# Self-attention without the key tile that no query of the first token tile sees; memory rows turned in two halves; residual added by token tile

## The chip, the cores and the metric

The kernel runs on one core of a Trainium2 chip. The metric is the device time of one execution in microseconds. The engines are TensorE (PE, with its weight loads PEld), VectorE (DVE), ScalarE (ACT), GpSimd (POOL) and SyncE (SP, which issues most DMAs).

## What is computed

Two decoder layers, one behind the other, for 256 tokens of width 2048, all in float32. Cut to what matters here:

```python
# first layer: branch a (chunked attention, 8 heads of 128), b (recurrence), c (attention on 256 memory rows, 4 heads of 256)
h = rms_norm(x, norm_g); proj = h @ w_in
sc = q_a @ k_a.T * 128 ** -0.5 + bias(distance)   # a query sees the 64-token chunks up to its own
ya = softmax(sc) @ v_a * silu(z_a)
m = rms_norm(mem, mem_norm_g); mk, mv = split(m @ w_mem_kv)
yc = softmax(c_q @ mk.T / 16) @ mv * silu(z_c)
x = x + (sigmoid(ga) * (ya @ w_up_a) + sigmoid(gb) * (yb @ w_up_b) + sigmoid(gc) * (yc @ w_up_c)) @ w_o
# second layer: branch q (causal attention with a linear bias, 8 heads of 128), GLA (4 heads, chunks of 64), convolution
h = rms_norm(x, norm1_w_2); proj = h @ w_in_2
ya = softmax(q @ k.T * 128 ** -0.5 - slope * distance, causal) @ v
b = cumsum(log_a, in chunks); state = decay * state + (k * exp(b_last - b)).T @ v   # GLA, chunk by chunk
x = x + mixed @ w_out
x = x + (silu(h2 @ w_gate) * (h2 @ w_up)) @ w_down;  out = rms_norm(x, final_norm_w)
```

With two token tiles of 128, no query of the first tile sees a key of the second, in branch a as in branch q. In branch c every query sees every memory row.

## The kernel before

All weights pass through one stream of units of up to 128 x 1024 numbers, planned at build time (`plan_stream`). SP loads a unit into one of four ring slots (`w_raw`), ACT rounds it to a high part (`hi`, L586), DVE subtracts to get a low part (`lo`, L952), and PE multiplies high x high, high x low and low x high (L1461 to L1463 where tokens are the rows of the result, L1470 to L1472 where they are its columns). ACT and DVE work three units ahead of PE (`LEAD`). A unit of the kinds "wide" and "rows" is 24 matmuls of 256 or 12 of 512 columns; a "trio" unit of the convolution (phases V0 to V7) is 18 of 256.

The order on each engine is written out by hand. `filler` hands out the units of a phase, and the code of a stage calls `fill(k)` on PE, ACT and DVE alike between its own steps, so that units of the stream stand between small steps that wait on one another. An engine works strictly in that order; engines wait for one another by semaphores.

The stages that the change touches:

- **Attention** (`attention`; "a" beside the units of phase C, "c" beside gate_c, "q" beside L). Per head, PE multiplies queries by keys for both token tiles (L1589), DVE scales and adds the bias (L1094), takes the maximum over both tiles (L1098) and negates it, ACT takes exponentials and sums (L741), DVE divides (L1110), PE transposes the four 128 x 128 tiles (L1604), DVE copies them out of PSUM (L1116), and PE multiplies values by them (L1614). POOL makes the bias: for "a" from a table in DRAM (L538 to L545), for "q" from distances (L556 to L565). For both, the second key tile of the first token tile is computed and masked.
- **Memory rows.** Beside gate_a, the 256 memory rows are normed and scaled (L1291). When all 48 units of gate_a are done, PE turns them, eight batches of four transposes (L1561); DVE copies two batches into a quarter (L1309), ACT rounds the quarter (L855) into `y_hi` and `y_lo`, which gate_a's units read until their end, and DVE subtracts (`mem_low`, L1299). Then the units of phase mem run.
- **Residual.** Behind each of the last four blocks of o, o2 and ffn_down DVE adds 128 x 2 x 512 numbers to `xr` (L974), and ACT squares the sums by token tile and adds them up (`row_sums`, L675). Behind o, DVE and ACT make the root and DVE scales rows (L1023) before PE can turn them (L1518) for Q. Behind ffn_down, DVE scales the columns by the norm's weight (`scale_piece`, L1395, after each block), reduces (L1416), and the rows leave by four DMAs, head and tail for each token tile (L447).
- **GLA** (beside V0 to V7). DVE sums the logarithms in 16 scans (L1340) and signals once; ACT makes decays by head; PE makes products inside a chunk and turns keys (L1793, L1796), then three key-value products (L1806), the third into the bank of the first, behind a wait for the state that DVE has made of the first (L1367), then four value products (L1811) and `fill(4)`.

## Time and profile before

| | |
|---|---|
| median of 3 runs | 3062.17 us (3062.04 to 3062.95) |
| profiled execution | 3063.9 us |
| its span, first to last instruction | 3062.2 us |
| mean granted clock of TensorE | 0.997 |
| busy PE, DVE, ACT, POOL | 98%, 54%, 44%, 3% |
| read from HBM | 511 MB, 168 GB/s over the span |

The page divides the span into 40 equal slices; PE is at 9 tenths or more in all but the first and the last. "Busy" counts a matmul to its modelled end, and matmuls overlap, so pace is better read from the starts of successive records than from a mean duration. A wait is shown with the instruction that released it. Every matmul has a record of its weight load; an f32 matmul outside the stream has two of each.

### The profile page before, as it was taken

Reading aid. Unit: us, or ns where it says so; the run is one execution under the profiler, and the core shown is the slowest. Engines: PE = TensorE matmul, PEld = TensorE weight load, DVE = VectorE, ACT = ScalarE, POOL = GpSimd, SP = SyncE. Lnnn points to the kernel's source line nnn. Section 1 sums busy time; section 2 is a strip of 40 time slices with the busy share of each in tenths; the row PEclk is TensorE's granted clock in tenths of the full one; section 3 lists DMA queues with packets and bytes.
Section 4 is the critical chain, followed back from the end, with each engine's and each line's share of the span. In section 5 each row is a group of like instructions: output and inputs, shape, how many; then the busy total and the mean of one; then the engine's idle time right before and its main releaser. Section 6 shows DMA issues by size and latency. Waiting matters only on the chain.

```text
span 3062.2 us, 44497 instructions
## 1 busy us (share of the span) xinstructions
PE 3001.8 (98%) x19042; PEld 2565.0 (84%) x19042; DVE 1664.4 (54%) x1975; ACT 1343.1 (44%) x1556; POOL 77.7 (3%) x186
## 2 busy tenths in 40 slices
PE   7999999999999999999999999999999999999998
PEld 7998888878987988889988889888888888888886
DVE  5555555585665465554554456545555544444444
ACT  5344434454454454444444444444444444444433
POOL 4000000001000000000000000000000000000000
PEclk9999999999999999999999999999999999999999
DMA  6444444456565655556556645666556666666554
GB/s 194 118 118 119 119 122 119 124 168 192 165 204 159 193 161 177 185 160 185 170 167 185 180 134 157 191 186 187 193 184 185 179 190 180 185 186 199 186 190 147
DMA packets 355098, 516.32 MB, mean 169 GB/s; under 512 B 18224, under 2 KB 137156, under 8 KB 354132
## 3 DMA queue, kind: packets, MB, share of 16 engines
q1 hardware_dynamic: 354132, 510.27, 55.7%
q0 software_dynamic: 768, 3.20, 0.4%
q8 instruction: 150, 2.46, 0.3%
q14 instruction: 48, 0.39, 0.0%
HBM read 511.29 MB, written 2.11 MB: 168 GB/s over the span
## 4 chain that ended last, share of the span: by engine, by line
PE 92%; DVE 4%; ACT 1%; issue 1%; SPq 1%; DMA 0%; DVEq 0%; ACTq 0%
PE gp L1461 21%; PE gp L1463 21%; PE gp L1462 21%; PE gp L1470 8%; PE gp L1472 7%; PE gp L1471 7%; PE ps L1626 4%; DVE w_lo L952 1%; PE ps L1518 1%; PE ps L1589 1%; PE ps L1614 1%; ACT w_hi L586 0%; PE ps L1575 0%; DMA w_raw<-in_w_in 0%; DVE arena L946 0%
## 5 line engine op out<-in xcount | busy, mean ns | idle before, releaser
L952 DVE TENSOR_TENSOR w_lo<-w_raw,w_hi 128x1024 fp32r<-128x1024 f32 (+2 forms) x976 | 1168.5, 1203 | 1038.4 <-ACT w_hi L586 1036.2
L586 ACT ACTIVATE w_hi<-w_raw 128x1024 fp32r<-128x1024 f32 (+2 forms) x976 | 1010.4, 1040 | 1152.5 <-PE gp L1463 894.7
L1461 PE MATMUL gp<-w_hi,h_hi 128*128 128x512 f32 x1920 | 768.4, 400 | 0.5 <-DVE y_lo L1130 0.5
L1462 PE MATMUL gp<-w_hi,h_lo 128*128 128x512 f32 x1920 | 758.4, 395 | 0.0
L1463 PE MATMUL gp<-w_lo,h_hi 128*128 128x512 f32 x1920 | 758.1, 395 | 0.0
L1470 PE MATMUL gp<-h_hi,w_hi 128*128 128x256 f32 x2080 | 607.8, 292 | 7.7 <-DVE w_lo L952 4.7
L1472 PE MATMUL gp<-h_hi,w_lo 128*128 128x256 f32 x2080 | 581.4, 280 | 0.0
L1471 PE MATMUL gp<-h_lo,w_hi 128*128 128x256 f32 x2080 | 581.2, 279 | 0.0
L1463 PEld LDWEIGHTS gp<-w_lo,h_hi 128*128 128x128 f32 x1920 | 360.3, 188 | 87.8
L1461 PEld LDWEIGHTS gp<-w_hi,h_hi 128*128 128x128 f32 x1920 | 360.3, 188 | 87.4 <-DVE y_lo L1130 0.7
L1462 PEld LDWEIGHTS gp<-w_hi,h_lo 128*128 128x128 f32 x1920 | 360.5, 188 | 84.5
L1470 PEld LDWEIGHTS gp<-h_hi,w_hi 128*128 128x128 f32 x2080 | 391.1, 188 | 19.7 <-issue 5.5
L1471 PEld LDWEIGHTS gp<-h_lo,w_hi 128*128 128x128 f32 x2080 | 391.8, 188 | 1.2
L1472 PEld LDWEIGHTS gp<-h_hi,w_lo 128*128 128x128 f32 x2080 | 391.3, 188 | 0.0
L1461 PE MATMUL gp<-w_hi,y_hi 128*128 128x512 f32 x416 | 165.4, 398 | 0.0
L1463 PE MATMUL gp<-w_lo,y_hi 128*128 128x512 f32 x416 | 164.3, 395 | 0.0
L1462 PE MATMUL gp<-w_hi,y_lo 128*128 128x512 f32 x384 | 151.7, 395 | 0.0
L1626 PEld LDWEIGHTS ps<-arena 64*64 64x64 f32 x3072 | 109.6, 134 | 41.5 <-issue 12.5
L1626 PE MATMUL ps<-arena 64*64 64x32 f32 (+2 forms) x3072 | 133.5, 227 | 7.6 <-DVE arena L1169 3.7
L1461 PE MATMUL gp<-w_hi,f_hi 128*128 128x512 f32 x352 | 139.3, 396 | 0.0
L1462 PE MATMUL gp<-w_hi,f_lo 128*128 128x512 f32 x352 | 139.2, 395 | 0.0
L1463 PE MATMUL gp<-w_lo,f_hi 128*128 128x512 f32 x352 | 139.2, 395 | 0.0
(286 smaller groups left out, 1998.7 us busy)
## 6 DMA issues: line engine op xcount, KB each, us to landing
w_raw<-in_w_in SPq DMA_DIRECT2D x384, 512.0 KB, 3.8
w_raw<-in_w_ffn_gate SPq DMA_DIRECT2D x88, 512.0 KB, 4.4
w_raw<-in_w_ffn_up SPq DMA_DIRECT2D x88, 512.0 KB, 4.3
w_raw<-in_w_ffn_down SPq DMA_DIRECT2D x88, 512.0 KB, 3.7
w_raw<-in_w_in SPq DMA_DIRECT2D x136, 256.0 KB, 3.3
w_raw<-in_w_in SPq DMA_DIRECT2D x128, 192.0 KB, 2.9
w_raw<-in_w_mem_kv SPq DMA_DIRECT2D x32, 512.0 KB, 4.2
w_raw<-in_w_o SPq DMA_DIRECT2D x32, 512.0 KB, 4.2
```

Of the source, the lines that this page charges most:

```text
L586: act.activation(w_hi[:, slot, 0:size], w_raw[:, slot, 0:size], ACT.Copy).then_inc(sem("hi_done"), 1)
L952: dve.tensor_tensor(w_lo[:, slot, 0:size], w_raw[:, slot, 0:size], w_hi[:, slot, 0:size].bitcast(F32), ALU.subtract)\
L1461: pe.matmul(o, xh, wh, start=(k == 0), stop=False)
L1462: pe.matmul(o, xl, wh, start=False, stop=False)
L1463: ins = pe.matmul(o, xh, wl, start=False, stop=(k == last_k))
L1470: pe.matmul(o, wh, x_hi[k], start=(k == 0 and c % 2 == 0), stop=False, skip_group_check=True)
L1471: pe.matmul(o, wh, x_lo[k], start=False, stop=False, skip_group_check=True)
L1472: ins = pe.matmul(o, wl, x_hi[k], start=False, stop=(k == last_k), skip_group_check=True)
L1518: ins = pe.transpose(cross[e % 2][:, c * T + a * P:c * T + (a + 1) * P], src[:, a, c * P:(c + 1) * P], ident[:])
L1589: ins = pe.matmul(ps[:, 2 + g % 2, tt * T:(tt + 1) * T], q[:, h * dt + d, tt * P:(tt + 1) * P], k[:, h * dt + d, :], start=(d == 0), stop= ...
L1614: ins = pe.matmul(psB[:, d * T:(d + 1) * T], v[:, kt, at:at + P], att_pt[:, kt, :], start=(kt == 0), stop=(kt == 1))
L1626: ins = pe.matmul(out[hh], left[hh], right[hh], start=(i == 0), stop=(i == len(terms) - 1))
```

## The change

- `key_range` leaves out the first token tile's second key tile in attention a and q. Scores, bias and probabilities of the first tile move to the columns 128 to 255 of their row of 512, so that the 384 columns in use lie together. Scores of the first tile and the second value product take 128 columns instead of 256, transposes go from four to three, the copy from 512 to 384 columns; the maximum is taken in two reductions, one for each token tile, in attention c too.
- The memory rows: PE turns the first two batches before gate_a's unit 40 and the next two before unit 42, the last four behind unit 47. DVE copies in the same places; the subtraction for quarter 0 comes behind the drain of gate_a, that for quarter 1 behind the copies of quarter 2.
- Residual: DVE adds token tile by token tile, and ACT's squares wait for each by itself. At the end, columns 0 to 1535 are scaled by the norm's weight at the seventh unit of a later block; columns 1536 on are scaled into `f_t` ahead of the last reduction, multiplied by the root behind it, and stored from there.
- GLA: after the four scans of the first head DVE signals and does one unit, and then the other twelve. PE does the third key-value product behind the four value products and one unit.

The diff, cut to its core:

```diff
...
+def key_range(which, tt):
...
+    return slice(P, T) if which != "c" and tt == 0 else slice(0, T)
...
 TURN_AT = 1
+MEM_TURN_AT = 40
...
             sp.wait_ge(sem(f"out_{part}{a}"), 1)
-            sp.dma_start(out_rows[a][:, cols], xr[:, a, cols]).then_inc(sem("out_stored"), 16)
+            src = xr[:, a, cols] if part == "head" else f_t[:, 1, a * 512:(a + 1) * 512]
+            sp.dma_start(out_rows[a][:, cols], src).then_inc(sem("out_stored"), 16)
...
         pool.wait_ge(sem(f"hankel_landed{h % 2}"), 16 * (h // 2 + 1))
-        pool.tensor_copy(bias[:, 0, 0:P], hank[:, 0:P][:, ::-1])
-        pool.memset(bias[:, 0, P:T], MASKED)
+        pool.tensor_copy(bias[:, 0, P:T], hank[:, 0:P][:, ::-1])
...
-        link(pool.memset(bias[0:64, 0, 64:P], MASKED))
+        link(pool.memset(bias[0:64, 0, P + 64:T], MASKED))
...
     pool.dma_start(l_up[0:16, :], dram["gla_w_up_2"].rearrange("l r n -> (l r) n")).then_inc(sem("up_landed"), 16)
-    link(pool.iota(q_dist[:, :, :], pattern=[[-P, 2], [1, T]], base=0, channel_multiplier=-1,
-                   allow_small_or_imprecise_dtypes=True))
-    link(pool.affine_select(out=q_dist[:, :, :], in_=q_dist[:, :, :], compare_op=ALU.is_ge, fill=MASKED,
-                            base=0, pattern=[[P, 2], [-1, T]], channel_multiplier=1))
+    for tt in range(2):
+        keys = key_range("q", tt)
+        dist, n = q_dist[:, tt, keys], keys.stop - keys.start
+        link(pool.iota(dist, pattern=[[1, n]], base=-P * tt, channel_multiplier=-1,
+                       allow_small_or_imprecise_dtypes=True))
+        link(pool.affine_select(out=dist, in_=dist, compare_op=ALU.is_ge, fill=MASKED,
+                                base=P * tt, pattern=[[-1, n]], channel_multiplier=1))
+    flat = lambda v: v[:, :, :].rearrange("p a b -> p (a b)")[:, P:2 * T]
...
             pool.wait_ge(sem("scores_read"), h0 + h - 1)
-        pool.tensor_scalar(q_bias[h % 2][:, :, :], q_dist[:, :, :], 2.0 ** -(h + 1), None, ALU.mult)\
+        pool.tensor_scalar(flat(q_bias[h % 2]), flat(q_dist), 2.0 ** -(h + 1), None, ALU.mult)\
...
-        ready(j)
...
         for a in range(2):
+            ready(j, a)
...
+    def residual_ready(m, a):
+        if a == 0:
+            seen.need("row_half")
+        else:
+            wait_evacuated(act, m)
...
             if m >= m1:
-                row_sums(m - m1, sq, lambda j: wait_evacuated(act, m1 + j))
+                row_sums(m - m1, sq, lambda j, a: residual_ready(m1 + j, a))
...
                 for tt in range(2):
-                    k = 2 * (g % 2) + tt
-                    ins = act.activation(s[:, tt, :], s[:, tt, :], ACT.Exp, bias=small[:, k:k + 1],
+                    k, keys = 2 * (g % 2) + tt, key_range(which, tt)
+                    ins = act.activation(s[:, tt, keys], s[:, tt, keys], ACT.Exp, bias=small[:, k:k + 1],
...
         elif kind == "residual":
-            dve.tensor_tensor(piece(xr, a), piece(xr, a), halves(g), ALU.add).then_inc(done, 1)
+            for t in range(2):
+                cols = xr[:, t, 512 * a:512 * a + 512]
+                ins = dve.tensor_tensor(cols, cols, g[:, t * 512:(t + 1) * 512], ALU.add)
+                if t == 0:
+                    ins.then_inc(sem("row_half"), 1)
+            ins.then_inc(done, 1)
...
         scale = (dt * P) ** -0.5
+        seen_keys = slice(key_range(which, 0).start, 2 * T)
+        flat = lambda v: v[:, :, :].rearrange("p a b -> p (a b)")[:, seen_keys]
...
                 dve.wait_ge(sem("bias_ready"), g + 1 - (4 if which == "q" else 0))
-            dve.scalar_tensor_tensor(s[:, :, :].rearrange("p a b -> p (a b)"), ps[:, 2 + g % 2, :], scale,
-                                     biases[h % len(biases)][:, :, :].rearrange("p a b -> p (a b)"),
+            dve.scalar_tensor_tensor(flat(s), ps[:, 2 + g % 2, seen_keys], scale, flat(biases[h % len(biases)]),
...
             dve.wait_ge(sem("scores_read"), g + 1)
-            link(dve.tensor_reduce(small[:, 8 + k:10 + k], s[:, :, :], AX, ALU.max))
+            for tt in range(2):
+                ins = dve.tensor_reduce(small[:, 8 + k + tt:9 + k + tt], s[:, tt, key_range(which, tt)], AX, ALU.max)
+            link(ins)
...
             for tt in range(2):
-                ins = dve.tensor_scalar(s[:, tt, :], s[:, tt, :], small[:, 4 + k + tt:5 + k + tt], None, ALU.mult)
+                keys = key_range(which, tt)
+                ins = dve.tensor_scalar(s[:, tt, keys], s[:, tt, keys], small[:, 4 + k + tt:5 + k + tt], None, ALU.mult)
...
                 dve.wait_ge(sem("pv_done"), g)
-            dve.tensor_copy(att_pt[:, :, :].rearrange("p a b -> p (a b)"), psA).then_inc(sem("pt_copied"), 1)
+            turned = 2 * T - seen_keys.start
+            dve.tensor_copy(att_pt[:, :, :].rearrange("p a b -> p (a b)")[:, 0:turned], psA[:, 0:turned])\
+                .then_inc(sem("pt_copied"), 1)
...
         fill(1)
-    fill.drain()
+    fill(MEM_TURN_AT - 12)
...
     for q in range(4):
+        if q == 1:
+            fill(2)
+        if q == 2:
+            fill.drain()
         if q >= 2:
+            mem_low(q - 2)
...
             ins.then_inc(sem("turn_copied"), 1)
-        if q:
-            mem_low(q - 1)
+    mem_low(2)
...
                                      0.0, ALU.mult, ALU.add)
-    ins.then_inc(sem("gla_cs"), 1)
-    fill(4)
+        if c == 3:
+            ins.then_inc(sem("gla_cs"), 1)
+            fill(1)
+    fill(3)
...
                 cross_low(tiles4(f_lo, i), tiles4(f_hi, i))
-        if m == m1 + 1:
-            seen.need("gain_landed", 16)
-        if m > m1:
-            scale_piece(m - m1 - 1)
+            if m > m1 and n == first[m] + 6:
+                if m == m1 + 1:
+                    seen.need("gain_landed", 16)
+                scale_piece(m - m1 - 1)
+    wait_evacuated(dve, m1 + 3)
+    for a in range(2):
+        ins = dve.tensor_tensor(f_t[:, 1, a * 512:(a + 1) * 512], xr[:, a, 1536:D], gain[:, 1536:D], ALU.mult)
+    ins.then_inc(sem("rows_scaled"), 1)
...
     seen.need("root_final")
-    dve.wait_ge(sem("rows_scaled"), 3)
+    dve.wait_ge(sem("rows_scaled"), 4)
...
     for a in range(2):
-        dve.scalar_tensor_tensor(xr[:, a, 1536:D], xr[:, a, 1536:D], stat[:, 8 + a:9 + a], gain[:, 1536:D],
-                                 ALU.mult, ALU.mult).then_inc(sem(f"out_tail{a}"), 1)
+        dve.tensor_scalar(f_t[:, 1, a * 512:(a + 1) * 512], f_t[:, 1, a * 512:(a + 1) * 512], stat[:, 8 + a:9 + a],
+                          None, ALU.mult).then_inc(sem(f"out_tail{a}"), 1)
...
             for tt in range(2):
+                keys = key_range(which, tt)
                 for d in range(dt):
-                    ins = pe.matmul(ps[:, 2 + g % 2, tt * T:(tt + 1) * T], q[:, h * dt + d, tt * P:(tt + 1) * P],
-                                    k[:, h * dt + d, :], start=(d == 0), stop=(d == dt - 1))
+                    ins = pe.matmul(ps[:, 2 + g % 2, tt * T + keys.start:tt * T + keys.stop],
+                                    q[:, h * dt + d, tt * P:(tt + 1) * P], k[:, h * dt + d, 0:keys.stop - keys.start],
+                                    start=(d == 0), stop=(d == dt - 1))
...
+        turned = [(0, 0, 0), (0, 1, P), (1, 1, T)] if which != "c" else \
+            [(kt, tt, kt * T + tt * P) for tt in range(2) for kt in range(2)]
+        pt = att_pt[:, :, :].rearrange("p a b -> p (a b)")
...
                 pe.wait_ge(sem("pt_copied"), g)
-            for tt in range(2):
-                for kt in range(2):
-                    ins = pe.transpose(psA[:, kt * T + tt * P:kt * T + (tt + 1) * P],
-                                       att_s[g % 2][:, tt, kt * P:(kt + 1) * P], ident[:])
+            for kt, tt, at in turned:
+                key = key_range(which, tt).start + kt * P
+                ins = pe.transpose(psA[:, at:at + P], att_s[g % 2][:, tt, key:key + P], ident[:])
...
                     at = (h * dt + d) * P
-                    ins = pe.matmul(psB[:, d * T:(d + 1) * T], v[:, kt, at:at + P], att_pt[:, kt, :],
-                                    start=(kt == 0), stop=(kt == 1))
+                    t0 = P if kt and which != "c" else 0
+                    ins = pe.matmul(psB[:, d * T + t0:(d + 1) * T], v[:, kt, at:at + P], pt[:, kt * T:(kt + 1) * T - t0],
+                                    start=(kt == 0), stop=(kt == 1), skip_group_check=True)
...
     heads_norm(2, cq_sq, fill, 3)
-    fill.drain()
...
+    fill(MEM_TURN_AT - 8)
     pe.wait_ge(sem("mem_scaled"), 2)
-    turn([[mem_rows[a][:, t * P:(t + 1) * P] for t in (2 * g, 2 * g + 1) for a in range(2)] for g in range(8)])
+    mem_tiles = [[mem_rows[a][:, t * P:(t + 1) * P] for t in (2 * g, 2 * g + 1) for a in range(2)] for g in range(8)]
+    turn(mem_tiles[:2])
+    fill(2)
+    turn(mem_tiles[2:4])
+    fill.drain()
+    turn(mem_tiles[4:])
...
         pe.wait_ge(sem("gla_a_read"), h + 1)
-        for c in range(3):
+        def kv(c):
             half = slice(64 * (c % 2), 64 * (c % 2) + 64)
-            if c == 2:
-                pe.wait_ge(sem("gla_s"), 3 * h + 1)
...
+        kv(0)
+        kv(1)
...
                           start=(e == 0 and tt == 0), stop=(tt == 0), skip_group_check=True)
-        fill(4)
+        fill(1)
+        pe.wait_ge(sem("gla_s"), 3 * h + 1)
+        kv(2)
+        fill(3)
...
```

## Rows read from the trace of the kernel before

**Rows 1.** the page: busy us (share) xinstructions; chain that ended last, share by engine
```profile
PE 3001.8 (98%) x19042; PEld 2565.0 (84%) x19042; DVE 1664.4 (54%) x1975; ACT 1343.1 (44%) x1556; POOL 77.7 (3%) x186
...
PE 92%; DVE 4%; ACT 1%; issue 1%; SPq 1%; DMA 0%; DVEq 0%; ACTq 0%
```

**Rows 2.** waits of PE: waiting line <- releaser: us in total, times, longest
```profile
PE ps L1518 <- DVE arena L1023: 20.2, 3, 13.7
PE gp L1470 <- DVE w_lo L952: 4.7, 3, 2.8
PE ps L1561 <- DVE arena L1309: 3.8, 2, 2.5
...
PE ps L1806 <- DVE arena L1367: 2.2, 4, 0.6
```

**Rows 3.** stretches: length, busy of PE, PEld, DVE, ACT, POOL, granted clock, DMA, GB/s
```profile
982.70:986.10 3.40, 3.18 (x14) 2.58 (x15) 2.97 (x8) 1.45 (x2) 0.00 (x0) 0.50 0.01 4
...
1330.90:1334.30 3.40, 3.19 (x16) 2.79 (x14) 1.81 (x3) 1.19 (x2) 0.00 (x0) 0.50 0.00 0
...
1774.80:1779.10 4.30, 4.28 (x36) 4.28 (x36) 2.92 (x7) 4.26 (x5) 0.00 (x0) 1.00 0.65 177
...
1781.50:1788.20 6.70, 6.03 (x28) 6.03 (x29) 4.80 (x8) 2.19 (x4) 0.00 (x0) 0.50 0.75 209
```

**Rows 4.** groups of PE by line: count | busy us, mean ns | idle
```profile
L1614 PE MATMUL ps<-arena 128*128 128x256 f32 x96 | 24.0, 378 | 0.0
L1589 PE MATMUL ps<-arena 128*128 128x256 f32 x96 | 23.6, 380 | 1.1 <-ACT arena L644 1.1
```

**Rows 5.** timeline of weight loads: start, length, line, shape, count; with the next
```profile
734.61 1.72 PEld L1589 LDWEIGHTS ps<-arena 128*128 128x128 f32 x8
736.35 0.19 PEld L1470 LDWEIGHTS gp<-h_hi,w_hi 128*128 128x128 f32 x1
...
742.12 0.46 PEld L1604 LDWEIGHTS ps<-ident,arena 128*128 128x128 f32 x4
742.55 0.19 PEld L1470 LDWEIGHTS gp<-h_hi,w_hi 128*128 128x128 f32 x1
...
1791.94 0.97 PEld L1811 LDWEIGHTS ps<-arena 128*128 128x128 f32 x8 [0.33 <-issue]
1792.82 0.19 PEld L1470 LDWEIGHTS gp<-h_hi,w_hi 128*128 128x128 f32 x1
```

**Rows 6.** timeline of PE around the turns of the memory rows
```profile
979.22 1.03 PE L1561 MATMUL ps<-ident,arena 128*128 128x128 f32 x8
982.80 3.77 PE L1561 MATMUL ps<-ident,arena 128*128 128x128 f32 x16 [2.54 <-DVE arena L1309]
...
988.98 0.36 PE L1470 MATMUL gp<-y_hi,w_hi 128*128 128x256 f32 x1
```

**Rows 7.** timeline of DVE in the same stretch
```profile
980.73 1.22 DVE L972 TENSOR_TENSOR arena<-arena 128x1024 f32<-128x1024 f32 x1
981.87 1.65 DVE L1309 TENSOR_SCALAR arena<-ps,vec 128x256 f32<-128x256 f32 x4
...
985.60 1.22 DVE L1299 TENSOR_TENSOR mem_lo<-arena,y_hi 128x1024 fp32r<-128x1024 f32 x1
```

**Rows 8.** timeline of DVE at the start of the GLA stage
```profile
1778.24 3.02 DVE L1340 TENSOR_TENSOR_SCAN arena<-ones,arena 128x64 f32<-128x64 f32 x16
...
1784.97 0.42 DVE L1350 TENSOR_TENSOR arena<-arena 128x256 f32<-128x256 f32 x1
```

**Rows 9.** additions of DVE by line; the first square at o (timeline of ScalarE)
```profile
L974 DVE TENSOR_TENSOR xr<-xr,gp 128x1024 f32<-128x1024 f32 x12 | 14.6, 1220 | 13.7 <-PE gp L1463 13.7
...
L1395 DVE TENSOR_TENSOR xr<-xr,gain 128x512 f32<-128x512 f32 x6 | 3.9, 685 | 0.0
...
1327.06 0.63 ACT L675 ACTIVATE arena<-xr 128x512 f32<-128x512 f32 x1 [2.99 <-DVE xr L974]
```

**Rows 10.** timeline of DVE at the end: the last reduction
```profile
3053.42 0.16 DVE L1416 TENSOR_REDUCE stat<-stat 128x2 f32<-128x8 f32 x1 [0.20 <-ACT f_t L675]
```

More of the change, by code:

```diff
@@ L802, in _ @@
             for j in range(4):
-                row_sums(j, n_junk, lambda j: act.wait_ge(sem(f"x_landed{j}"), 16))
+                row_sums(j, n_junk, lambda j, a: act.wait_ge(sem(f"x_landed{j}"), 16))
             row_root()
@@ L924, in _ @@
                 if m >= m1:
-                    row_sums(m - m1, halves(f_t[:, 0, :]), lambda j: wait_evacuated(act, m1 + j))
+                    row_sums(m - m1, halves(f_t[:, 0, :]), lambda j, a: residual_ready(m1 + j, a))
             row_root()
@@ L1758, in _ @@
             heads_norm(2, cq_sq, fill, 3)
+            fill(MEM_TURN_AT - 8)
+            pe.wait_ge(sem("mem_scaled"), 2)
+            mem_tiles = [[mem_rows[a][:, t * P:(t + 1) * P] for t in (2 * g, 2 * g + 1) for a in range(2)] for g in range(8)]
+            turn(mem_tiles[:2])
+            fill(2)
+            turn(mem_tiles[2:4])
             fill.drain()
-            pe.wait_ge(sem("mem_scaled"), 2)
-            turn([[mem_rows[a][:, t * P:(t + 1) * P] for t in (2 * g, 2 * g + 1) for a in range(2)] for g in range(8)])
+            turn(mem_tiles[4:])
             run(unit, "mem")
```

## The prediction

> **What bounds the kernel now.** I read the page first: TensorE (PE) is busy for 98% of the span, and the chain that ended last runs through PE for 92% of it [rows 1]. So a change is worth what it takes off PE's queue, plus the PE waits that it ends. Second I read the list of PE's waits [rows 2]: they are few, and four of them lie where the change works: PE for the normalized rows ahead of a projection (L1518, 20.2 us in three places, of which I use the one at 1326 us), for w_lo (4.7 us), for copies of turned memory rows (L1561, 3.8 us) and for the states of the gated linear attention, GLA (L1806 on L1367, 2.2 us in four waits). Neither attention with eight heads shows up there on its own lines: inside them PE has no wait, and its instructions alone set the pace. Third I read the timelines of those four places, and last the granted clock in stretches: 1.00 nearly everywhere (2.4 GHz), but 0.50 (1.2 GHz) in three stretches, each behind a wait of PE [rows 3].
>
> **Part 1, attention a and q (16 heads).** Per head the change takes off: half of one score matmul (256 to 128 key columns), one of four transposes, half of one probability-value matmul. An f32 matmul stands in the trace as two records: 96 for 48 matmuls on each of the two lines [rows 4]. Eight records of 256 columns take from 734.61 to 736.35, 0.2175 us each; eight of 128 columns from 1791.94 to 1792.82, 0.110 each; four transposes from 742.12 to 742.55, 0.108 each [rows 5]. So the halves are real: per head 4 records x (0.2175 - 0.110) + 0.108 = 0.54 us, and 16 heads give 8.6 us. I take 8.4, because the first record of the 128-column group took longer than the rest. Bounds: 8.7 (records exactly halved, 0.109) and nothing (no saving). Beside it, VectorE (DVE) and ScalarE work on fewer columns, the maximum becomes two reductions instead of one, and GpSimd's distance table four instructions instead of two; all of that lies under matmul units, since PE waits for none of it now. Were that cover gone, the cost would be the second reduction, under 0.69 us a head (the price of the 512-column one is about that of the 512-column addition in [rows 9]). DMA issues are unchanged in number and order here.
>
> **Part 2, memory rows turned in two halves.** Now PE starts the 32 transposes at 979.22, when gate_a is through, and the first memory matmul at 988.98 [rows 6]: 9.76 us for work of 32 x 0.108 = 3.5. DVE paces it: the last merge until 981.95, then copies (four in 1.65) and splits (1.22) in turn [rows 7]. After the change 16 transposes stand among gate_a's last eight units and cost their own 16 x 0.108 = 1.7 us. Their added wait for mem_scaled is met long before. DVE waits there for each turn; behind it stand w_lo of the units after, which have three units of lead against 3.3 us of copies: covered. (36 matmuls of 256 columns take 4.3 us [rows 3], so a unit of 24 of them, or of 12 with 512 columns, takes 2.8, and three take 8.) ScalarE's rounding of the first two quarters still waits for the end of gate_a, since it writes over y_hi, but lies beside DVE's merge. What is left behind gate_a, on DVE: merge until 981.95, split of quarter 0 until 983.1, two copies until 983.9 (PE may turn tile 6), two more until 984.8 (tile 7), 0.43 for its four transposes, and PE starts the memory matmuls at about 985.3. New cost 985.3 - 979.2 + 1.7 = 7.8 against 9.76: 1.9 us, less some 0.2 for the drains, 1.7. The clock is at half from 982.7 to 986.1 now, mostly under transposes. If it falls as long after the last turn as now, 0.7 us of memory matmuls run at half: 0.4 us. I take 1.3. Bounds: 1.9, and 0 (a whole stretch of 3.4 us at half falls on memory matmuls, 1.7 us).
>
> **Part 3, start of the GLA stage.** DVE's 16 scans take 3.02 us from 1778.24 [rows 8], and w_lo for PE stands behind them (the longest wait in that row of [rows 2], 2.8 us). Now one unit follows four scans: 12 x 3.02/16 = 2.3 us earlier. But PE next waits for the decayed queries and keys, whose last instruction ends at 1785.39 [rows 8], behind all scans and four w_lo in both kernels. So PE is through its sixth unit at about 1782.1 and then waits until 1785.4, where it now gets through at about 1786.2 (w_lo at 1782.1, then a unit of 18 such matmuls, 2.1 us, doubled by the clock of 0.50 [rows 3]). What is late next takes most of the gain: I take 0.8 us. Bounds: 0 (the clock falls later, on what follows), and 1.8 (it doesn't fall, and what is lost at half rate from 1786.2 to 1788.2 comes back, 1.0 us).
>
> **Part 4, third key-value product moved.** PE waits four times, 2.2 us in all, for the state behind L1367 [rows 2]. After the change four other products and a unit (3.0 us) lie in between, far more than DVE's 0.5 us: 2.2 us gained. Instead DVE waits for that product, with w_lo of the fourth unit on behind it; PE has three units, 6.3 us, until it needs that, and DVE two instructions and one w_lo, about 2 us. Bounds: 2.6, and 1.5 (a part comes back as a wait for w_lo).
>
> **Part 5, residual by token tile.** One addition of 1.220 us becomes two of 0.685 [rows 9], and ScalarE's squares start after the first: 0.53 us. At the change from o to Q, where PE waits for this chain from end to end (the first square waits for L974 [rows 9]), that is 0.5 us. At o2 the row sums lie under the next units. At the end of the kernel the squares end 0.5 us sooner, but DVE now has the two scalings of the last columns ahead of its reduction: 2 x 0.685 from about 3052.1 puts the reduction at 3053.4, where it is now [rows 10]; the stores start no earlier. The earlier scalings (0.685 each) lie under units of 2.8 us. The shorter last instructions only help the last store, which lies behind three others: 0. Bounds for all: 0.3 and 1.9 (0.5, plus 0.5 at the end, plus 0.9 if the first eight transposes behind 1330.9 get the full clock [rows 3]).
>
> **Sum.** 8.4 + 1.3 + 0.8 + 2.2 + 0.5 = 13.2 us. The profiled execution took 3063.9, its span is 3062.2 and the median of the runs 3062.17; 1.7 us lie around the span, and the runs without profile are as much shorter. 3062.2 - 13.2 = 3049.0, which I take for the median too.
>
> **Rivals.** (a) Halving columns doesn't pay: a record of 128 columns behind one of 256 keeps the longer pace, or the heads turn out paced by DVE. Against it: the pace in [rows 5], and the lack of waits. Then 13.2 - 8.4 = 4.8: 3057.4. Chance 0.04.
> (b) The clock. The waits that stay (3.9 us ahead of tile 6 and 3.3 us ahead of the GLA products) leave PE idle in one piece, and the half rate then falls on matmuls instead of transposes: two stretches of 3.4 us at 0.50, 1.7 us each: 3052.4. For it: all three stretches of [rows 3] lie behind such waits; against it: as much was lost before. Chance 0.11.
> The Trainium skill ("TensorE: Matmul & The Clock Gate", section "Why this matters for your kernels") asks for no idle gaps between bursts of matmuls, as the clock falls back to half behind one. That speaks against half-turned rows, which leave a longer gap at the end of gate_a; by that rule (b) is the case. The trace agrees with the rule as far as it goes: 0.50 behind each of the three waits [rows 3].
> (c) The clock stays up in all three places: 0.4 + 1.0 + 0.9 us more, and the end gives 0.5: 3046.2. Chance 0.11.
> (d) Slower: the GLA stage. DVE is shut out behind the moved product for the 3.0 us that it comes later, w_lo comes too late, and PE stands for as long in each head, with a stretch of half clock behind it: 4 x (3.0 + 1.7) = 18.8, and the 2.2 are not won: 3049.0 + 21.0 = 3070.0. It decides once DVE's lag there passes 6.3 us, which is needed three times over. Chance 0.03.
>
> **How the numbers follow.** The forecast holds 0.71, with its own range 3046.5 to 3051.5. From 3045.0 to 3053.6 it takes in (b) and (c) and the bounds of parts 2, 3 and 5; (a), (d) and half of the remaining spread stay out. A measurement of this kernel can tell about 0.2%, 6.1 us, from no change: the forecast, (b) and (c) are faster by more (0.93), (a) is within (0.04), (d) is slower (0.03).
>
> **What would show it.** Part 1: the records of the score and value lines stay at 96 each, but a third of them are 128 columns at 0.11, the transposes fall from 80 to 64, and no wait of PE on those lines appears. Part 2: 16 transposes inside gate_a without a gap, and some 6 us between its last unit and the first memory matmul. Part 3: PE's longest wait for w_lo falls under 1 us, and a wait on the line of L1793 appears. Part 4: the waits of L1806 on L1367 are gone. Part 5: the first square at o starts 0.5 us sooner behind the last matmul; the reduction at the end does not. The prediction is wrong if the heads keep their length, if new waits for w_lo appear inside the GLA heads, or if the stretches at 0.50 grow.

## The result, and the profile after

The changed kernel takes 3055.94 us (median of 11 runs, 3054.21 to 3060.00), the kernel before, run beside it, 3065.09 (11 runs, 3062.04 to 3067.30). The ratio is 0.997, with 0.9962 to 0.9978 as its 95% interval: 9 us faster, 7 to 12 by the interval. The prediction was 3049.0, from 3045.0 to 3053.6: the sign was right, the time lies outside. Two things are missing: the kernel before is 2.9 us slower than the three runs that stood ahead of the prediction, and the gain is 9.2 us instead of 13.2.

The page of the changed kernel (busy us and share by engine; shares of the chain) answers [rows 1]: PE is still the bound.

```profile
PE 3001.5 (98%) x19026; PEld 2566.8 (84%) x19026; DVE 1657.6 (54%) x2009; ACT 1341.5 (44%) x1556; POOL 73.4 (2%) x180
...
PE 93%; DVE 4%; ACT 1%; issue 1%; DMA 1%; SPq 0%; DVEq 0%; ACTq 0%
```

Its waits of PE answer [rows 2] (us in total, times, longest). L1556 turns rows ahead of a projection, L1599 memory rows, L1842 starts a GLA head. The four waits of the third product for the state are gone (its line is L1853 now), the wait for w_lo has shrunk from 2.8 to 1.0 at most, and in its place 3.1 us of waiting stand ahead of the first GLA product (3.3 forecast).

```profile
PE ps L1556 <- DVE arena L1045: 18.6, 3, 13.6
PE ps L1599 <- DVE arena L1342: 3.8, 1, 3.8
...
PE ps L1842 <- DVE arena L1384: 3.1, 1, 3.1
...
PE gp L1508 <- DVE w_lo L969: 2.5, 3, 1.0
...
PE ps L1853 <- DVE arena L1393: 1.1, 2, 0.6
```

The groups of the two attention lines and of the turns (count, busy us, mean ns, idle) answer [rows 4]: 96 records on each line, a third of them 128 columns wide, 64 transposes, and no new wait (the 1.1 us stood in [rows 4] too).

```profile
L1659 PE MATMUL ps<-arena 128*128 128x256 f32 x64 | 17.1, 378 | 0.0
L1628 PE MATMUL ps<-arena 128*128 128x256 f32 x64 | 17.0, 380 | 0.0
...
L1649 PE MATMUL ps<-ident,arena 128*128 128x128 f32 x64 | 10.2, 272 | 0.0
L1628 PE MATMUL ps<-arena 128*128 128x128 f32 x32 | 6.3, 278 | 1.1 <-ACT arena L655 1.1
L1659 PE MATMUL ps<-arena 128*128 128x128 f32 x32 | 6.1, 274 | 0.0
```

What differs most is the clock. These stretches of the changed kernel (length, busy time of each engine, granted clock, DMA share, GB/s) answer [rows 3]. At the level of 0.50 (1.2 GHz) there are now six: three at places that no edit touches (240 and 312 us in the recurrence, 657 ahead of attention a), and the one behind o lasts 10.24 us instead of 3.4, with PE at work in 7.65 of them.

```profile
240.53:243.94 3.41, 3.41 (x28) 3.07 (x28) 0.48 (x2) 0.00 (x0) 0.00 (x0) 0.50 0.59 159
312.21:315.62 3.41, 3.41 (x29) 3.07 (x28) 0.84 (x3) 1.06 (x1) 0.00 (x0) 0.50 0.51 151
656.96:660.37 3.41, 3.41 (x10) 2.70 (x9) 0.00 (x0) 1.48 (x2) 0.00 (x0) 0.50 0.69 246
988.05:991.46 3.41, 3.41 (x16) 3.41 (x17) 3.38 (x6) 1.64 (x2) 0.00 (x0) 0.50 0.00 0
1329.38:1339.62 10.24, 7.65 (x35) 7.28 (x35) 7.77 (x10) 3.12 (x4) 0.00 (x0) 0.50 0.05 6
1783.36:1786.77 3.41, 3.17 (x15) 3.17 (x16) 1.81 (x4) 0.00 (x0) 0.00 (x0) 0.50 1.01 274
```

**Where the time went, stretch by stretch.** ScalarE rounds the weights of each of 976 units, and that instruction waits until PE has freed a slot (at some units for the weights themselves, where their load lands later). So the start of the n-th of them tells how far PE is, in every kernel at the same n. The table holds how much later (+) each kernel passes a stretch than the profile of the kernel before (stretches named by its times). It serves for the experiments too: e1 is the kernel before once more, e12 the changed one once more, e3 attention alone, e4 all but attention. Each column is one execution; those of after and e1 are the slowest of their runs (3060.00 and 3071.89 us).

| stretch | predicted | after | e12 | e3 | e4 | e1 |
|---|---|---|---|---|---|---|
| to 712.6 (no edit) | 0 | +5.0 | +0.2 | +1.4 | +4.8 | +6.2 |
| attention a, to 873.5 | -4.2 | -3.6 | -3.8 | -3.6 | 0.0 | 0.0 |
| memory rows, 943.0 to 1014.7 | -1.3 | -0.4 | -0.4 | -0.1 | -0.7 | +1.8 |
| o to Q, 1320.2 to 1362.3 | -0.5 | +1.5 | +1.7 | +0.2 | +1.4 | +1.9 |
| attention q, to 1734.6 | -4.2 | -4.4 | -4.4 | -4.4 | -0.3 | -0.3 |
| GLA, 1776.8 to 1945.0 | -3.0 | -1.9 | -1.9 | -1.3 | -1.1 | -1.6 |
| the rest | 0 | -0.1 | -0.1 | 0.0 | -0.1 | 0.0 |
| span | -13.2 | -3.9 | -8.7 | -7.7 | +4.0 | +8.0 |

Two things stand out. Attention pays 8 us wherever it is in (8.8 in e5, e6 and e7 below, where attention q gives 5.2). And the unchanged kernel, profiled again (e1), lies 8 us from its own first profile, in rows where no instruction differs and nearly all of it at stretches of half clock: the profile that the prediction was worked from was one with little of it.

### The profile page after: what moved, and what is told of

It is laid out like the page before. It is cut to its first block, busy times and chain, and to the rows that moved or that the text cites. A ratio compares the mean times of both kernels' runs of the same rounds, so it can differ in the third digit from the quotient of the medians.

```text
span 3058.3 us, 44494 instructions
## 1 busy us (share of the span) xinstructions
PE 3001.5 (98%) x19026; PEld 2566.8 (84%) x19026; DVE 1657.6 (54%) x2009; ACT 1341.5 (44%) x1556; POOL 73.4 (2%) x180
## 4 chain that ended last, share of the span: by engine, by line
PE 93%; DVE 4%; ACT 1%; issue 1%; DMA 1%; SPq 0%; DVEq 0%; ACTq 0%
PE gp L1499 21%; PE gp L1500 21%; PE gp L1501 21%; PE gp L1508 8%; PE gp L1510 7%; PE gp L1509 7%; PE ps L1671 4%; DVE w_lo L969 1%; PE ps L1556 1%; PE ps L1628 1%; PE ps L1659 1%; PE ps L1613 1%; ACT w_hi L597 0%; DVE arena L963 0%; DMA w_raw<-in_w_in 0%
```

## The experiments

**Study 1: the same kernels again, and the change in two parts.** e1 and e2 have no edit. e3 takes only the hunks with key_range (scores, softmax, transposes, products, bias), e4 all others.

e1: 

> The kernel before, unchanged, in other executions. Theory 1 (TensorE's clock falls to half for a few us at places that differ from one execution to the next; the three times that stood ahead of the prediction were low ones): the runs spread over some 5 us, their median is about 3065, and the profile shows stretches at half clock that are not the three of the profile before (982.7, 1330.9, 1781.5), some of them in the recurrence ahead of 660 us. Rival (the profile of before is typical): median about 3062.2, the same three stretches, 13.7 us in all.

Measured: 3064.95 (11 runs, 3061.14 to 3071.89), ratio 1.0001 (0.9992 to 1.0010); the shared runs of the kernel before in this study have 3065.04 as their median (24 runs). So the base is 3065, and 3062.2 was near the low end. The stretches of its profile: half clock in the recurrence and ahead of attention a, none in the GLA stage, and 10.24 us at the memory rows and behind o.

```profile
240.94:244.35 3.41, 3.41 (x24) 3.19 (x24) 0.23 (x1) 0.16 (x1) 0.00 (x0) 0.50 0.54 154
...
988.46:998.70 10.24, 8.66 (x38) 7.58 (x39) 9.74 (x20) 4.31 (x5) 0.00 (x0) 0.50 0.01 3
1336.62:1346.86 10.24, 7.46 (x34) 7.09 (x35) 7.58 (x10) 3.29 (x4) 0.00 (x0) 0.50 0.01 1
1780.00:1800.00 20.00, 14.73 (x115) 13.25 (x113) 12.98 (x31) 13.17 (x16) 0.00 (x0) 1.00 0.50 137
```

e2: 

> The changed kernel, unchanged, in other executions. Theory 1: median about 3056; the profile shows the same steps against the profile of before (attention a -3.6, q -4.4, GLA -1.9 us), but the stretches at half clock (5 of 3.4 us and one of 10.2 in its first profile) lie elsewhere in part; those at 240, 312 and 657 us, where nothing was changed, need not come back. Rival (the change itself brings them): the same six stretches, 27.3 us in all ahead of the end.

Measured: 3056.41 (6 runs), ratio 0.9970 (0.9959 to 0.9981). The stretches at 240, 312 and 657 did not come back; those at the memory rows (3.41), behind o (10.24) and in the GLA stage (3.41) did. So the first three differ from one execution to the next (e1 has them in the unchanged kernel), the other three go with places where PE waits.

e3: 

> Only the masked key tile left out of attentions a and q; memory rows, GLA and residual as before. Theory 1 (the parts add up): by the trace 16 heads come 0.45 to 0.55 us shorter each, 8.0 us in all against the kernel before, and the time 8 us lower. Theory 2 (units beside the heads run slower for it): the heads come 0.52 us shorter on their own lines, but the units inside them lose 0.1 us a head and more, and the time is under 6 us lower. Rival a of the prediction (halves do not pay): no more than 1 us.

Measured: 3056.35 (7 runs), ratio 0.9970 (0.9959 to 0.9981): as low as the whole change, 8.7 us below 3065.04, and 8.0 by the table, so rival (a) is out.

e4: 

> The change without its attention part: memory rows half turned, GLA start, third product moved, residual by token tile. Theory 1: by the trace, clock apart, about 2.1 (memory rows) + 1.9 (both GLA edits) + 0.5 (residual) = 4.5 us less, in the time some 1 to 5 us less, as the stretches at half clock fall. Theory 2 (what these edits win is lost to the clock, which falls on matmuls in place of transposes and idle time): within 1 us of the kernel before.

Measured: 3066.41 (11 runs), ratio 1.0002 (0.9993 to 1.0011). The other edits, which the prediction put at 4.8 us, move the time by nothing that can be measured: 1.4 us more by the medians, from 2 us less to 3 more by the interval. That is nearer to theory 2, though the low end of theory 1 (1 us less) is not excluded. In the table its edited stretches give 0.5 us together (memory rows, o to Q, GLA, the rest).

**Study 2: a product moved again, PE's waits filled, the residual undone.** The filling is transposes of the identity into PSUM that the next block overwrites:

```diff
+            def keep_busy(m, n):
+                if m >= 2:
+                    wait_evacuated(pe, m - 2)
+                for _ in range(n):
+                    pe.transpose(gp[:, m % 2, 0:P], ident[:], ident[:])
...
+            turn(mem_tiles[4:6])
+            keep_busy(phases["mem"][0], 32)
+            turn(mem_tiles[6:])
```

e5 moves the product:

```diff
-                fill(1)
                 pe.wait_ge(sem("gla_s"), 3 * h + 1)
                 kv(2)
-                fill(3)
+                fill(4)
```

e5: 

> The changed kernel, but the third key-value product stands right behind the four other products, with no unit ahead of it (so four units instead of three come behind it). Theory 1 (the moved product pays only 0.3 us of its 0.55 us a head because two records alone between units cost an entry and an exit of their own): four products take 0.9 us, near DVE's 0.5 us for the state, so no wait comes back and each GLA head is 0.2 to 0.4 us shorter than in the changed kernel, 0.8 to 1.6 us in all by the trace. Theory 2 (the unit in between is needed): a wait of PE for the state returns, 0.2 us or more a head, and nothing is won. In the time alone, within 2 us of the changed kernel.

Measured: 3057.03 (8 runs), ratio 0.9972 (0.9962 to 0.9982). The GLA stage is 1.9 us shorter than in the profile of before, as in the changed kernel. Theory 1 falls: a product alone between units is not what limits the gain. Nor did the wait of theory 2 return: PE's waits on that line come to 0.8 us, 1.1 in the changed kernel.

e6: 

> The changed kernel, with transposes of the identity, written where nothing is read, put into PE's waits: 50 ahead of the first rows, 32 ahead of the last memory tiles, 40 and 9 at the change from o to Q, 28 ahead of the GLA products. Theory 1 (the half clock follows PE's idle time in these waits): the stretches at half clock at 983, 1325 and 1780 us are gone or shorter, and each gives back 1.2 to 2 us on what stood behind it; the clock is up sooner at the start; 3 to 6 us less in all, median 3050 to 3053. Rival (the clock falls whatever PE does there): the stretches stay, time within 1 us of the changed kernel, or longer by the transposes that run at half rate.

Measured: 3053.21 (5 runs), ratio 0.9958 (0.9945 to 0.9970). That is about 3 us below the three medians of the changed kernel (3055.94 to 3056.42), which did not run beside it. No half clock is left at the memory rows, behind o or in the GLA stage; at 240 and 312, where nothing was filled, it stands. At the start the clock went up at 7.7 us, under the transposes, but fell again from 14.5 to 21.3. Theory 1 held for the waits that were filled in the stages, not for the start.

e7 (one addition of 1024 columns again): 

> The change without its residual part (one addition of 1024 columns, squares behind it). Theory 1 (the residual part wins 0.47 us of waiting at the change from o to Q, but the half clock lasts longer there): the wait of PE there is 5.2 us again, in the time 0.5 us more to 1 us less than the changed kernel. Rival (its gain comes through): 0.5 us more than the changed kernel, with as long a stretch at half clock (10.2 us).

Measured: 3056.26 (6 runs), ratio 0.9968 (0.9957 to 0.9980). PE waits 5.25 us behind o again (4.78 in the changed kernel), and the stretch at half clock there lasts 10.24 us here too. So the long stretch comes without the residual edit too. By the measure of the table o to Q takes 2.0 us more here than in the profile of before, against 1.3 to 1.7 with the edit (after, e2, e5, e12): the edit's 0.47 us come through, and are too few for the time to show.

e8: 

> The kernel before with the same kind of idle transposes in the same waits (50 at the start, 24 and 11 at the memory rows, 43 and 9 at the change from o to Q, 26 ahead of the sixth unit of the GLA stage). Theory 1: the half clock leaves these places here too, and the difference to the changed kernel with idle transposes is what the change takes off PE's queue with the clock out of the way: 8.0 (attention) + 1.3 (memory rows) + 0 (GLA start, where DVE sets the end) + 1.6 (third product) + 0.5 (residual) = 11.4 us. Rival (the edits other than attention pay nothing even at an even clock): 8 us.

Measured: 3063.91 (11 runs), ratio 0.9994 (0.9985 to 1.0003), 10.7 us above e6: between the two theories, and with a stretch at 655 us, where nothing was filled. Study 4 repeats the comparison better.

**Study 3: the filling in two kernels side by side.** 18 transposes were added at the fourth sum of squares ahead of attention a, where PE does not wait: a mistake that cost both kernels about 2 us there.

e9: 

> Only the attention part of the change, with idle transposes in PE's waits (76 at the start, 18 at the last sum of squares ahead of attention a, 24 and 11 at the memory rows, 43 and 9 at the change from o to Q, 26 ahead of the sixth unit of the GLA stage). It stands beside the whole change with the same filling, on the same chip. Theory 1 (the other parts pay once the clock is even): this one is 4 us slower than the whole change so filled: 1.4 (memory rows) + 2.2 (third product) + 0 (GLA start) + 0.3 to 0.5 (residual). Theory 2 (they pay nothing): within 1 us of it.

e10: 

> The whole change with idle transposes in PE's waits: as in the filled kernel of the study before, but 76 instead of 50 at the start, so that they reach to the first rows, and 18 more at the last sum of squares ahead of attention a. Theory 1: no half clock at the four places, none at 655 us, full clock from the first rows on; a further 1 to 3 us less than the kernel filled before, median 3050 to 3052.5, and 4 us less than the attention part alone so filled. Rival: the start is paced by the rows' arrival and VectorE, so nothing more is won there: median about 3053.

Measured: e9 3059.30 (11 runs), e10 3055.06 (6 runs): 4.2 us apart, as theory 1 has it. But e10 is no faster than e6, as its rival says: part of that is the misplaced filling, and e10 has a stretch at half clock behind it at 654.7. In e11 the 18 stand at the third sum, where PE does wait.

e11: 

> The whole change with idle transposes in PE's waits, the 18 ahead of attention a now at the third sum of squares, where PE waits 2.45 us for ScalarE (in the study before they stood at the fourth, where PE does not wait, and cost 2 us there in both kernels). Theory 1: the wait is filled without a delay, no half clock falls at 655 us, at the memory rows, at the change from o to Q or in the GLA stage; 3 us less than the changed kernel on the same chip, median 3052 to 3053.5. Rival (the filling's gain of 3 us was chance): within 1 us of the changed kernel.

Measured: 3048.35 (5 runs, 3047.20 to 3050.49), ratio 0.9944 (0.9932 to 0.9957). The changed kernel beside it (e12): 

> The changed kernel, unchanged, on the chip of the filled one. Theory 1: median about 3056, ratio to the kernel before 0.997, 3 us above the filled one; its profile has half clock at the memory rows, at the change from o to Q and in the GLA stage again. Rival: within 1 us of the filled one.

Measured: 3056.42 (7 runs), ratio 0.9967 (0.9955 to 0.9980). The filled one is 8.1 us faster; only 3 were expected. The stretches of e11 around the filled waits are at 1.00 throughout; the one left, at the start, leaves the kernel level with the profile of before at 712.6 (table of study 4).

```profile
15.45:22.27 6.82, 5.28 (x25) 4.62 (x23) 6.82 (x10) 2.37 (x3) 5.82 (x13) 0.50 0.51 122
...
977.00:990.00 13.00, 12.56 (x108) 11.99 (x107) 12.50 (x16) 6.91 (x7) 0.00 (x0) 1.00 0.15 50
1320.00:1336.00 16.00, 15.60 (x134) 14.91 (x133) 12.02 (x17) 6.96 (x11) 0.00 (x0) 1.00 0.33 90
1768.00:1790.00 22.00, 21.34 (x174) 20.17 (x175) 15.27 (x35) 8.28 (x12) 0.00 (x0) 1.00 0.51 137
```

**Study 4: the even-clock ledger, four kernels filled alike on one chip.**

e13: 

> The kernel before with idle transposes in PE's waits: 76 at the start, 18 at the third sum of squares ahead of attention a, 24 and 11 at the memory rows, 43 and 9 at the change from o to Q, 26 ahead of the sixth unit of the GLA stage. Theory 1 (the half clock ate the gain): no half clock there; this is the base of an even-clock ledger, median 3058 to 3062, and the whole change so filled lies 11 to 12.5 us below it. Theory 2 (the other edits pay nothing at any clock): the whole change so filled lies 8 us below it.

e14: 

> Attention part alone, filled at the same waits as the kernel before. Both theories: 8 us below the kernel before so filled. Theory 1: 4 us above the whole change so filled; theory 2: level with it.

e15: 

> All but the attention part, filled at the same waits (32 transposes in one piece at the memory rows, 28 ahead of the GLA products, 40 and 9 at the change from o to Q). Theory 1: 3.5 to 4.5 us below the kernel before so filled: 1.4 (memory rows), 2 (third product), 0.3 to 0.5 (residual), 0 (GLA start). Theory 2: level with it, within 1 us.

e16: 

> The whole change, filled, as in the study that gave 3048.35; here beside the three others on one chip. Theory 1: 11 to 12.5 us below the kernel before so filled, 4 below attention alone. Theory 2: 8 below the kernel before so filled, level with attention alone.

| | e13 before | e14 attention | e15 the rest | e16 whole | e11 whole, another chip |
|---|---|---|---|---|---|
| time, us | 3066.33 | 3055.04 | 3058.64 | 3051.10 | 3048.35 |
| ratio to the kernel before | 0.9999 | 0.9972 | 0.9980 | 0.9957 | 0.9944 |
| 95% interval | 0.9990-1.0008 | 0.9960-0.9983 | 0.9971-0.9988 | 0.9944-0.9971 | 0.9932-0.9957 |
| to 712.6 | +2.9 | +2.5 | +2.7 | +1.5 | 0.0 |
| attention a | 0.0 | -3.8 | 0.0 | -3.6 | -3.8 |
| memory rows | -0.5 | -0.5 | -2.0 | -2.0 | -2.0 |
| o to Q | -0.9 | -0.9 | -1.2 | -1.2 | -1.1 |
| attention q | 0.0 | -4.6 | 0.0 | -4.4 | -4.4 |
| GLA | +1.7 | -1.0 | -3.7 | -3.8 | -3.8 |
| span | +3.2 | -8.2 | -4.2 | -13.5 | -15.2 |

Theory 2 falls. The whole is 3.9 us below attention alone (4 expected; 3053.19 to 3058.94 in the runs of e14, 3050.35 to 3052.68 in those of e16), after 4.2 in study 3, and the other edits alone are 7.7 below the filled kernel before. But all three differences from e13 are some 3.5 us larger than expected: 11.3 for attention (8), 7.7 for the rest (3.5 to 4.5), 15.2 for the whole (11 to 12.5). And e13 itself, expected at 3058 to 3062, is no faster than the kernel before without filling (3065.45 beside it). So e13 is a poor base. In its profile 2.7 us of this lie in the GLA stage (+1.7, against -1.0 in e14), at the second head: ScalarE waits 3.40 us for a load of weights (1.87 in e8), DVE comes later for it, PE waits 2.03 us for DVE's copy (no such wait is over 0.5 in the profile of before) and 0.54 for the state, and a stretch at half clock falls behind. The windows of e13 show it beside the filled wait, and the timelines of ACT and PE what stands ahead of it:

```profile
1773.00:1790.00 17.00, 15.14 (x127) 14.37 (x125) 11.83 (x28) 11.24 (x14) 0.00 (x0) 1.00 0.49 133
1871.07:1874.48 3.41, 3.41 (x17) 3.41 (x18) 1.66 (x4) 0.00 (x0) 0.00 (x0) 0.50 0.12 31
...
1866.40 0.85 ACT L586 ACTIVATE w_hi<-w_raw 128x768 fp32r<-128x768 f32 x1 [3.40 <-DMA w_raw<-in_w_in]
...
1869.05 0.70 PE L1828 MATMUL ps<-arena 64*128 64x256 f32 x4 [2.03 <-DVE arena L1359]
1870.30 0.70 PE L1828 MATMUL ps<-arena 64*128 64x256 f32 x2 [0.54 <-DVE arena L1367]
```

Whether the other runs of e13 are slow for the same reason is not shown.

With that wait and stretch left out (the GLA stage of e14, -1.0, or of e8, -1.2, as the base), the edits take off 3.6 to 3.8 + 1.4 + 0.3 + 4.4 + 2.4 to 2.9 + 0.1 (the end) = 12.2 to 12.9 us at an even clock; the prediction had 13.2. (The 4.4 is attention q in e16; it is 4.6 in e14 and 5.2 in e6, by the two paces that the last section shows.)

## Why the prediction was wrong, by its own steps

Two steps failed: the base, and the clock behind the waits that stay. The sum charged 0.4 us for the clock at the memory rows and, at o to Q and ahead of the GLA products, no more than the profile of before had. By the table the changed kernel loses about 6 us to it at these three places (after against e16: 1.6, 2.7 and 1.9), the profile of before 2.4 (against e13: 0.5 and 0.9; against e14: 1.0). The difference, an estimate from these columns, is most of the 4.0 us that the gain lacks. One of the prediction's own signs of being wrong came with it: the stretches at 0.50 grew, from 13.7 us at these places to 17.1.

**The base.** The step "3062.2 - 13.2 = 3049.0, which I take for the median too" failed by 2.9 us. Three runs within 1 us of each other and one profile that agreed with them looked like a sharp number; over 11 runs the kernel before spreads by 5 us, and its median is 3065.09. From that base the same sum would have given 3051.9, still 4.0 below the measured time. In e1 most of what is over lies ahead of 712.6, where no edit works, and the changed kernel meets it too.

**Part 1, 8.4 us:** 8.0 in the changed kernel, 8.2 in e12, 8.8 in e5 to e7. The halves are real. The units beside the heads ran a little slower in attention a (see the last section), which is why a head there gives 0.45 us and one in q 0.55.

**Part 2, 1.3 us: only 0.4, and the clock is the term that failed.** The mechanics came out as worked. The 16 turns inside gate_a cost 1.75 us (1.7 forecast; by the measure of the table, 0.87 and 0.88 at their two places). Behind it, where [rows 6] had 9.76 us from the first turn to the first memory matmul, there are 6.39 (6.1 forecast):

```profile
982.43 1.03 PE L1599 MATMUL ps<-ident,arena 128*128 128x128 f32 x8
987.27 1.90 PE L1599 MATMUL ps<-ident,arena 128*128 128x128 f32 x8 [3.80 <-DVE arena L1342]
...
988.82 0.56 PE L1508 MATMUL gp<-y_hi,w_hi 128*128 128x256 f32 x1
```

That is 1.6 us. But the stretch at 0.50 from 988.05 to 991.46 lies on memory matmuls, of which the first takes 0.56 us here and 0.36 in [rows 6]; before, the stretch ended at 986.1, under turns that DVE paced. The forecast charged 0.4 us for the clock; it took 1.2. With the wait filled, the edit pays 1.4 (e15 against e13).

**Parts 3 and 4, 3.0 us: 1.9,** and less than that against e1 and e3, where the stage without these edits is 1.6 and 1.3 us shorter than in the profile of before. Part 3 gave its 0.8 us against that one profile, and nothing against the kernel: from the start of the last matmul of the stage's third unit to the first GLA product it is 12.61 us in the profile of before (1773.57 to 1786.18), 11.87 in the changed kernel (1771.73 to 1783.60), but also 11.87 in e1 (1783.19 to 1795.06), where no half clock fell there. DVE's chain to the decayed keys sets it. The gain was the half clock of [rows 3]; in the changed kernel it falls behind the wait instead, on the products and the unit:

```profile
1783.60 1.22 PE L1842 MATMUL ps<-arena 128*128 128x128 f32 x4 [3.07 <-DVE arena L1384]
1784.61 0.63 PE L1845 MATMUL ps<-ident,arena 128*128 128x128 f32 x2
1784.90 0.56 PE L1508 MATMUL gp<-h_hi,w_hi 128*128 128x256 f32 x1
```

With that wait filled the same three (e11) take 0.71, 0.38 and 0.36 us:

```profile
1770.88 3.22 PE L1856 MATMUL ps<-ident 128*128 128x128 f32 x28
1774.11 0.71 PE L1860 MATMUL ps<-arena 128*128 128x128 f32 x4
1774.66 0.38 PE L1863 MATMUL ps<-ident,arena 128*128 128x128 f32 x2
1774.80 0.36 PE L1508 MATMUL gp<-h_hi,w_hi 128*128 128x256 f32 x1
```

Part 4's 2.2 us are there at an even clock: the two edits together give 2.7 to 2.9 in e15 and e16 against e14, 2.4 to 2.6 against e8.

**Part 5, 0.5 us: a loss of 1.5 to 1.7 in its place.** The first square at o stands 0.5 us sooner behind the last matmul (starts at 1327.65 against 1327.06 in [rows 9], with the last matmul 1.05 us later) and from that matmul to PE's first transpose it is 4.78 us instead of 5.25, so the step itself was right (e7 shows the same). But the forecast took the 3.4 us of half clock there for fixed, or gone at best. It was 10.24 in every profile of an unfilled kernel but two (3.41 in the profile of before, 6.83 in e3): in all five with the edit and in two of the four without. The last of it lies on the units of Q. At the end of the kernel the reduction comes 0.1 us sooner behind the residual's start than before, 2.53 us against 2.63 [rows 10]: nothing, as said.

```profile
3047.02 1.28 DVE L993 TENSOR_TENSOR xr<-xr,gp 128x512 f32<-128x512 f32 x2 [8.88 <-PE gp L1501]
...
3049.55 0.15 DVE L1454 TENSOR_REDUCE stat<-stat 128x2 f32<-128x8 f32 x1
```

**The rivals.** (a) and (d) are out. (b) names what happened: the half rate falls on matmuls behind the waits that stay. It was priced for the two waits of parts 2 and 3 alone; the change from o to Q cost more than either. From the base of 3065.1 its sum gives 3055.3, near the measured 3055.94, but partly by luck, as it counts two stretches where three places lost time. (c) is what the filling brings about. With the waits filled, none of the nine profiles (e6, e8 to e11, e13 to e16) has a stretch at 0.50 at these three places. The rule of the Trainium skill that the prediction cited beside (b), on idle gaps between bursts of matmuls, agrees with that. Where the Trainium skill ("TensorE: Matmul & The Clock Gate", section "Part 4: PE-mode transpose") has it that transposes do not count as work for the clock as matmuls do, these runs differ, and they decide: in the changed kernel 28 to 40 transposes of the identity were all that stood in those waits, and the clock stayed at 1.00.

**What stays open.** Why the half clock comes at 240, 312 and 655 us in some executions and not in others: with the start it is worth up to 6 us to 712.6, where no edit works. The Trainium skill ("TensorE: Matmul & The Clock Gate", section "What's actually happening") says that the supervision of the clock runs on freely and does not start anew with a kernel; places that differ between executions of one kernel (after, e2, e12) agree with that, but no run here tests it. The filling did not make the start even, and five or six runs of e11, e16 and e6 are few: 3048 to 3053 is what is known of the filled kernel. Its median is below those of the kernel before and of the changed kernel in each of them (e6, e11, e16), though only e11 had the changed kernel beside it, and there the intervals (0.9932 to 0.9957, and 0.9955 to 0.9980 for the changed kernel beside it) hardly touch.

## What to carry to other kernels

An edit that takes work off the bound engine paid here (attention: 8.4 us forecast, 8.0 to 8.8 by the table). Those that only move or shorten a wait paid once the engine was not left idle in one piece, because behind such a wait the work ran at half the clock. So look at each remaining wait of PE for what is behind it, and where nothing useful can be moved there, try filling it with transposes that nobody reads: here 8 us beside the changed kernel on one chip, nearly as much as the change itself, and, against medians of the changed kernel from other chips, about 3 (e6), 5 (e16) and 1 (e10, with its misplaced filling). And take the base from many runs and more than one profile: half-clock stretches of one execution are not the kernel's.

## What the runs showed of the hardware

How long the half clock lasts behind the same wait differs between executions: behind o it was 3.41 us in one profile of an unfilled kernel, 6.83 in one and 10.24 in seven.

Transposes alone bring the clock up. In e11 the first 76, with no matmul ahead of them, start every 0.21 us until 5.22 us and every 0.11 us from there on.

The pace of a unit's matmuls beside attention has two values with the clock at 1.00 in both: twelve of 256 columns take from 764.72 to 766.13 (1.41 us) in one unit of the profile of before and from 770.76 to 772.12 (1.36) in another. Between the turns and the value matmuls of a head all units run at the one or all at the other. In attention a of the profile of before six of the eight heads had the faster one behind their turns, in the changed kernel three: three times 48 matmuls, 0.21 us slower each time, are the missing 0.6 us there. No run here shows what decides it.
